# Column blocks of 368, 368 and 352 in place of 364, 364 and 360 in a one-core encoder layer

### Which function is being tuned?

```python
h = rmsnorm(x) * (1 + scale1) + shift1
u = h @ w_in                      # columns: pool | z | xBC | dt | gate_a | gate_b
a = pool_mixer(u.pool)            # windows of 2/4/8/16, group maps
b = ssd_mixer(u.z, u.xBC, u.dt)   # conv, chunked scan, gate, grouped norm
x += gate1 * ((sigmoid(ga) * (a @ w_a) + sigmoid(gb) * (b @ w_b)) @ w_out)
h2 = rmsnorm(x) * (1 + scale2) + shift2
x += gate2 * ((silu(h2 @ w_gate) * (h2 @ w_up)) @ w_down)
y = rmsnorm(x)
```

### What does the change do?

The first two blocks become 368 columns wide and the last, which is what remains of 1088, becomes 352. The blocks start at columns 0, 368 and 736 in place of 0, 364 and 728. Everything that runs over `SUBS` follows: matmuls, evictions of PSUM, and the cut of the last block at column 1024 between prompt and sample. Counts of instructions, semaphores and transfers stay as they are.

```diff
-THIRD = 364
+THIRD = 368
 SUBS = [(0, THIRD), (THIRD, THIRD), (2 * THIRD, T - 2 * THIRD)]
```

### What does the profiler show before the change?

The page is one execution under the profiler, slowest core; times in us unless marked ns, Lnnn a source line. Parts: engine busy times, 40 slices in busy tenths (PEclk is TensorE's granted clock), DMA queues, the critical chain, the costliest instruction groups (busy, mean ns, idle before and its releaser), DMA issues.

```text
span 2379.5 us, 36180 instructions
## 1 busy us (share of the span) xinstructions
PE 2253.9 (95%) x14008; PEld 2169.9 (91%) x14008; DVE 1216.1 (51%) x2000; ACT 630.2 (26%) x1038; POOL 119.4 (5%) x157
## 2 busy tenths in 40 slices
PE   4999999995999999979998998999999999999996
PEld 2999999995999999879998997799999999999996
DVE  2587355554666666635666445534433444433446
ACT  4412122223444444412212333221111111111112
POOL 1000000000110101011100000010000000000002
PEclk9999999997999999969999999999999999999998
DMA  7456333334566666533313333211111111111114
GB/s 269 136 165 194 92 94 94 94 94 126 172 199 194 185 191 201 161 116 111 93 64 139 113 132 119 84 41 46 43 44 44 44 44 44 44 44 44 44 35 159
DMA packets 312709, 258.90 MB, mean 109 GB/s; under 512 B 13443, under 2 KB 285509, under 8 KB 311615
## 3 DMA queue, kind: packets, MB, share of 16 engines
q1 hardware_dynamic: 255392, 203.85, 28.0%
q10 hardware_dynamic: 53343, 41.84, 5.5%
q0 software_dynamic: 3904, 12.26, 1.5%
HBM read 195.69 MB, written 62.21 MB: 108 GB/s over the span
## 4 chain that ended last, share of the span: by engine, by line
PE 86%; issue 6%; DVE 4%; ACT 1%; DMA 1%; ACTq 0%; POOL 0%; SPq 0%; DVEq 0%; POOLq 0%
PE PS L1047 27%; PE PS L1366 22%; PE PS L1223 12%; PE PS L1382 10%; PE PS L1339 3%; PE PS L1211 3%; PE PS L1272 2%; PE PS L1204 1%; PE PS L1132 1%; PE PS L1412 1%; PE PS L1192 1%; DVE ada_sum L1494 1%; DMA bc_head<-in_d_skip 1%; PE PS L1283 0%; DVE pool_s L1796 0%
## 5 line engine op out<-in xcount | busy, mean ns | idle before, releaser
L1437 DVE TENSOR_TENSOR w_lo<-w_raw,w_hi 128x1024 fp32r<-128x1024 f32 x156 | 197.9, 1269 | 488.0 <-ACT w_hi L650 487.8
L1047 PE MATMUL PS<-act_a_hi,w_hi 128*128 128x364 f32 (+1 forms) x1296 | 432.3, 334 | 14.3 <-DVE act_a_lo L1756 9.6
L1047 PE MATMUL PS<-act_a_lo,w_hi 128*128 128x364 f32 (+1 forms) x1296 | 430.1, 332 | 0.0
L1047 PE MATMUL PS<-act_a_hi,w_lo 128*128 128x364 f32 (+1 forms) x1296 | 429.9, 332 | 0.0
L1366 PE MATMUL PS<-act_b_hi,w_hi 128*128 128x364 f32 (+1 forms) x1056 | 347.5, 329 | 4.1 <-DVE act_b_lo L1563 3.6
L1366 PE MATMUL PS<-act_b_lo,w_hi 128*128 128x364 f32 (+1 forms) x1056 | 347.7, 329 | 0.0
L1366 PE MATMUL PS<-act_b_hi,w_lo 128*128 128x364 f32 (+1 forms) x1056 | 347.5, 329 | 0.0
L650 ACT ACTIVATE w_hi<-w_raw 128x1024 fp32r<-128x1024 f32 x156 | 164.7, 1055 | 462.7 <-PE PS L1047 211.0
L1047 PEld LDWEIGHTS PS<-act_a_hi,w_hi 128*128 128x128 f32 x1296 | 247.4, 191 | 20.6 <-DVE act_a_lo L1756 10.0
L1047 PEld LDWEIGHTS PS<-act_a_lo,w_hi 128*128 128x128 f32 x1296 | 247.4, 191 | 0.0
L1047 PEld LDWEIGHTS PS<-act_a_hi,w_lo 128*128 128x128 f32 x1296 | 247.2, 191 | 0.0
(11 more groups left out here) (262 smaller groups left out, 3402.3 us busy)
## 6 DMA issues: line engine op xcount, KB each, us to landing
w_raw<-in_w_in SPq DMA_DIRECT2D x64, 512.0 KB, 5.0
acs_in<-acs_c SPq DMA_DIRECT2D x36, 512.0 KB, 6.0
ada<-in_w_ada SPq DMA_DIRECT2D x16, 1024.0 KB, 5.5
gp_s<-gp ACTq DMA_DIRECT2D x24, 544.0 KB, 4.2
w_raw<-in_w_ffn_gate SPq DMA_DIRECT2D x22, 512.0 KB, 3.9
w_raw<-in_w_ffn_up SPq DMA_DIRECT2D x22, 512.0 KB, 3.9
w_raw<-in_w_ffn_down SPq DMA_DIRECT2D x22, 512.0 KB, 3.6
xs_in<-xs_c SPq DMA_DIRECT2D x36, 256.0 KB, 3.1
```

Of the source, the lines that this page charges most:

```text
L1047: e = pe.matmul(PS[:, n, 0:w], wt[a], at_[b][:, o:o + w], start=(k == 0 and q == 0), stop=(k == len(steps) - 1 and q == 2))
L1437: dve.tensor_tensor(w_split[v][1][:, :], w_raw[v][:, :], w_split[v][0][:, :].bitcast(F32), ALU.subtract)\
```

### What were the times without the change?

| what | value |
|---|---|
| time, median of 3 runs | 2378.61 us (2378.39 to 2379.31) |
| span of the profiled execution | 2379.5 us |
| TensorE matmul busy | 2253.9 us (95%), 14,008 matmuls |
| TensorE weight load busy | 2169.9 us (91%) |
| VectorE busy | 1216.1 us (51%) |
| ScalarE busy | 630.2 us (26%) |
| matmuls that run over `SUBS` with split weights | 11,232: 4,608 on L1047, 3,168 on L1366, 1,728 on L1223, 1,440 on L1382, 144 on L1132, 144 on L1412 |

### What happened to the run time?

The kernel needs nearly the same time, 0.48% less.

| what | before | after |
|---|---|---|
| time, median | 2378.50 us (4 runs, 2377.65 to 2379.31) | 2368.19 us (4 runs, 2363.05 to 2370.30) |
| ratio, 95% interval | | 0.9952 (0.9938 to 0.9966) |
| span of the profiled execution | 2379.5 us | 2366.5 us |
| mean granted clock in it | 0.966 | 0.970 |

The kernel is faster by 10.3 us, 0.4 to 0.5%. The forecast was 23.5 us: the sign was right, the size less than half.

The account below looks back on a forecast made before the run. TensorE was taken to bound the kernel, mostly through the block loop's matmuls. The last block's 25 us, less 1 to 2 us for waits, left 23.5 us of gain and a forecast of 2355 us, range 2350 to 2363 us.

Parts of the forecast that it names:

- TensorE bounds the kernel and nothing takes its place: Whole kernel: TensorE is 86% of the chain of waits and busy 736.91 of 740 us, so one matmul's cost counts.
- The last block falls by 6.7 ns per matmul, 25 us in all: Last block of the block loop: 16 charged columns fewer, to about 159.5 ns, over 3,744 matmuls.
- The moving columns are charged in steps of 16, so 364, 360 and 368 cost the same: Matmuls of the block loop: 364 and 360 columns both pay for 368, 166 ns; 352 is 22 steps.
- The 13 ns that were added to the columns: Every matmul: a constant on top of columns at 2.4 GHz, read from 512-column matmuls 227 ns apart.
- the 368-column blocks cost what 364 do: First two blocks: widened to 368 columns, they should cost what 364 columns cost before, 166 ns per matmul.
- The rival, a floor at 166 ns for any width up to 368: Matmuls with split (fp32r) weights: 352 columns cost 166 ns too, time about 2380 us; within 0.2% was given 0.09.
- The prediction's argument against it, 50 one-column matmuls in 6.02 us: One-column matmuls: at 120 ns each, they were taken to make a floor set by the weight load unlikely.
- VectorE and ScalarE stay off the path: Evictions: four columns more in two blocks, eight fewer in the third; VectorE busy 286 of 740 us, no cost.
- One to two microseconds are lost elsewhere to waits: Stretches where TensorE waits for a transfer or split weight: 1 to 2 us of the gain turn into waiting.

### Why was the prediction right or wrong?

The change widens the first two column blocks from 364 to 368 tokens and narrows the last from 360 to 352; 2355 us were forecast (2350 to 2363), and 2368.2 were measured, from 2378.5. **The main cause of the gap: the first two blocks became dearer, where they had been forecast to cost the same.** Over the trace the last blocks gave 25.5 us back at full clock, and the first two took 12.9. A price is here the distance from the start of one matmul to the start of the next.

- *TensorE bounds the kernel and nothing takes its place.* Right. Its share of the chain of waits is 86% before and after, and in the feed-forward part it is busy 736.92 of 740 us. With only the last block narrowed the kernel took 2355.8 us, 22.8 less: such a gain reaches the end.

- *The last block falls by 6.7 ns per matmul, 25 us in all.* The sum was right (25.5), by way of two errors that cancel. In the feed-forward part a matmul fell by about 8 ns, from 166.6 to 158.5; in the scan the last blocks gave only 1.5 us, as every second one stayed at 166 ns with 352 columns. Only 3.3 of the 8 ns are the eight columns that went, at 2.4 GHz. The rest depends on the place: with operands shifted by 16 to 128 bytes in a bare stream the same block cost 159.8 to 162.4 ns.

- *The moving columns are charged in steps of 16, so 364, 360 and 368 cost the same.* This is the step that failed. It was drawn from two widths that cost 166 ns and one, 512, that cost 227; other explanations fit those three numbers too. A bare stream of matmuls, with TensorE alone at work, gave 162.2 ns for 356 columns, 170.0 for 372, 173.3 for 376 and 176.1 for 384: no steps. What 360 columns had paid above 364 was no rounding, but the place: in the same stream 364 columns cost 166.7 ns from column 0, 162.2 from column 364 and 165.0 from column 368. The 13 ns that were added to the columns are no constant either: they were read from 512 columns in the layer, and in the bare stream 512 columns had 19.1 ns more than their time at 2.4 GHz.

- *Therefore the 368-column blocks cost what 364 do.* Wrong as a consequence: they cost 0.6 ns more in the first block and 2.7 in the second on the feed-forward's input products, and over all 7,488 matmuls of the two blocks 1.7 ns on average, 12.9 us in all. It isn't the four columns by themselves, which are 1.7 ns at 2.4 GHz. In the bare stream at the kernel's addresses, 364 columns at the new starts cost 166.9 and 168.7 ns, and 368 columns 167.0 and 168.5. In the layer, with the first two blocks cut back to 364 columns at their new starts, the second still cost 167.9 ns on average against 165.9 at its old start, and the kernel took 2369.4 us.

- *The rival, a floor at 166 ns for any width up to 368.* Wrong, as the kernel got faster and most last blocks cost 158.5 ns, though it had a point: 352 columns do cost 166 ns in half of the scan's last blocks. The prediction's argument against it, 50 one-column matmuls in 6.02 us, stood on fp32 operands and not on fp32r ones, and mixed two clocks: most of them were 112 ns apart and the last ones, at half clock, 213.

- *VectorE and ScalarE stay off the path.* Right: VectorE is busy 293 of the 740 us there, and TensorE is as busy there as before.

- *One to two microseconds are lost elsewhere to waits.* The size fits: all other full-clock intervals took 1.2 us more; that they are waits wasn't shown. The granted clock moved too: 161 us of the profiled execution before ran at half clock and 142 us of the one after. Intervals that touch half clock gave 2.9 of the 13.0 us between the two. The changed kernel's runs spread over 7 us; those of before over 2 us in this comparison and over 8 in a later one.

**What sets a block's price is shown as far as this:** a stream of the same matmuls with all other engines idle, its tiles at the kernel's addresses, gives 166.5, 166.0 and 166.5 ns for the old blocks and 167.0, 168.5 and 158.4 for the new ones, the prices of the feed-forward part within 0.3 ns. So these prices need nothing but TensorE and its operands at their addresses, and no traffic of other engines. With the activations 16 bytes further up in the stream, the new blocks cost 3.4 ns *more* than the old in sum, in place of 5.0 less. In the layer itself, 64 bytes more, with nothing else changed, took 5.3 us off the old kernel (2372.6 us). What inside TensorE makes the price depend on addresses is open. So is what else takes part: with the first two blocks cut back to 364 columns, the untouched last block cost 158.4 ns in 27 of 44 units and 166.0 in the others, 161.2 on average, and in the bare stream all units had the low price.

The Trainium skill's page "TensorE: Matmul & The Clock Gate", section "Back-to-back issue gap", gives the isolated gap at full clock as N / 2.4 + 2.5 ns. That the gap has no steps of 16 columns agrees with the streams here. Its constant doesn't agree, and the measurement decides: with these fp32r operands, matmul after matmul, the traces show between 10.5 and 16.7 ns up to 400 columns.

### What carries over to other kernels?

Equal distances at two neighbouring widths don't prove a rounding step. Before a sum of thousands of matmuls is put on 2 ns each, look in the trace for the same width at another start. Give the range the whole scatter of what a matmul costs beyond its columns: here there were 6 ns between the cheapest and the dearest, and 7,488 x 1.7 ns was the miss. Where TensorE runs matmul after matmul, cutting columns and placing tiles can be tried on a bare stream at the kernel's own addresses, which told the six prices of the feed-forward part within 0.3 ns. It didn't tell the whole kernel: with all activations 64 bytes up it made the old blocks 9 us cheaper, and 5.3 were measured. Choose sizes and offsets by such a table and not by a rule of alignment, since starts at multiples of 16 columns were not cheaper as such: 368 columns cost 165.5 ns at column 0 and 168.9 at column 720.

### What did the runs show of the hardware?

- A shift of operands by 16 to 128 bytes moved the mean price of a block of 24 matmuls by between 3.0 ns down and 4.0 ns up, of some 165, and by 6.4 ns up in one unit (weights 128 bytes up). It moved the sum of three blocks by up to 7.5 ns (494.0 to 501.5, weights 16 bytes up).
- The distances within a block repeat in fixed patterns, such as 155, 159, 157, 162 ns for 352 columns and 166, 167, 167 for 360. A block of 352 columns can be in either: in the scan of the changed kernel the two alternate from unit to unit. The second pattern is 166.7 ns, 400 cycles of 2.4 GHz, for 352, 360 and 364 columns alike. In the bare stream many means are whole numbers of cycles (384 for 352 columns, 400 for 360, 408 for 372), but not all: 364 columns from column 364 take 162.2 ns, about 389.3 cycles.
- At half clock the remainder is gone: the median distance is 307 ns for 368 columns and 293 for 352, which are the columns at 1.2 GHz. The 10 to 17 ns of full clock don't show there.
- Matmuls of one column, each with its own weights, follow each other at 112 ns at full clock and 213 at half clock (L1272, fp32 operands). The 50 that took 6.02 us before the change hold both. At 112 ns this is no floor for 352 columns.
